# State-space layer of a hybrid decoder step: row reads, tap matmuls, PSUM banks and one DMA queue rearranged

## The diff under test

Six things are done.

- The reads of row tiles 0, 2 and 3 wait for one weight tile less than before; tiles 1 and 4 follow where tiles 0 to 2 were read, and the others follow the write of the last tile.
- `outputs(s)` is split into `taps_of(s)` and `states_of(s)`. Taps 0 and 1 now stand ahead of any wait for the scan, and taps of a later pair stand between the states of earlier ones.
- The turns of the four pairs go to three pairs of PSUM banks (4, 0, 4, 2), not one, and the sample's sums and turns to other banks.
- The last pair's turns stand ahead of the gate's first product, not within it.
- ScalarE's and VectorE's steps are put in a new order to match: `hi_out` comes later than the next gelu, and the first weight's low part (`los(g0)`) is made between the first two `lo_out`.
- The read of `wsh`, 4 MB, is issued by GpSimd, not by ScalarE.

```diff
@@ -111,7 +111,7 @@
 NB8 = NCH // NBK
 W_LAM, W_B, W_BT, W_MU = 1, 2, 3, 4
 SB_STATE, SB_TAPS = 1, 2
-YS_BANK, TURN_BANK, FIN_BANK, STATE_BANK, TURNED_BANK = 3, 2, 2, 5, 4
+YS_BANK, TURN_BANK, FIN_BANK, STATE_BANK = 5, 4, 2, 5
 
 INV2PI = 1.0 / (2.0 * math.pi)
 MAGIC = 12582912.0
@@ -414,7 +414,14 @@
             return (6, 2)[s % 2]
 
         turned_y = (ta[:, :, :].rearrange("p a t -> p (a t)")[:, 0:2 * SEQ], yr2[:, :, :].rearrange("p a t -> p (a t)"))
-        pair_ps = ps[:, TURNED_BANK:TURNED_BANK + 2, :].rearrange("p a (j t k) -> p t (a j) k", t=2, k=NCH)
+
+        def turned_bank(s):
+
+            return (4, 0, 4, 2)[s]
+
+        def pair_ps(s):
+
+            return ps[:, turned_bank(s):turned_bank(s) + 2, :].rearrange("p a (j t k) -> p t (a j) k", t=2, k=NCH)
 
         def pair_of(dst, s):
 
@@ -465,9 +472,9 @@
             sem("dec_" + n) for n in ("uv", "pt", "tr", "tr_a", "tr_d", "s", "max", "exp", "p_tr", "p_sb", "o", "o_sb", "rows",
                                       "logw", "w", "w_norm", "w_ps", "lat_ps", "fin", "of", "oh", "ol"))
         d_le = sem("dec_lat_rows")
-        r_in, RI_0 = [sem("s5_rows_in0"), sem("s5_rows_in1"), x_in[3], x_in[4]], [0, 0, 32, 16]
+        r_in, RI_0 = [sem("s5_rows_in0"), sem("s5_rows_in1"), x_in[3], x_in[4]], [0, 0, 16, 16]
         r_out, R_0 = [s_in, p_in], [64, 48]
-        r_w, r_wsh, r_tap, r_tsh, r_new, s_us = x_in[2], x_in[3], c_in, [x_in[4], c_in], g_in, g_tr
+        r_w, r_wsh, r_tap, r_tsh, r_new, s_us = x_in[2], gf_in, c_in, [x_in[4], c_in], g_in, g_tr
         RW_0, RWSH_0, RTAP_0, RTSH_0, RNEW_0, US_0 = 16, 16, 48, [48, 64], 240, 2
         y_tr, y_sb, y_out = sem("y_tr"), sem("y_sb"), sem("y_out")
         y_sa, YA_0 = s_y3, 0
@@ -830,14 +837,16 @@
                     sp.wait_ge(r_in[t % 4], RI_0[t % 4] + 16)
                 sp.dma_start(ush[:, place(t), :], dr_u[t].rearrange("g c i n -> (c i) g n")).then_inc(r_in[t % 4], 16)
 
+            sp.wait_ge(w_used, at["glu"] - 1)
+            for t in (0, 2, 3):
+                rows_in(t)
             sp.wait_ge(w_used, at["glu"])
-            for t in range(3):
-                rows_in(t)
+            rows_in(1)
+            rows_in(4)
             sp.wait_ge(s_us, US_0 + 1)
             sp.dma_start(dr_u[KD - 1].rearrange("g c i n -> (g c) (i n)"), ta[:, 1, 0:SEQ]).then_inc(r_out[1], 16)
-            for t in range(3, KD - 1):
+            for t in range(5, KD):
                 rows_in(t)
-            rows_in(KD - 1)
             sp.wait_ge(s_kd, 1)
             sp.dma_start(dr_k.rearrange("t g c e o -> (g c) t (e o)")[:, :, (L - 1) * GC:(2 * L - 1) * GC],
                          ktc.rearrange("p t j c -> p t (j c)")).then_inc(r_tap, 16)
@@ -1218,9 +1227,6 @@
                         if half == 1 and d == 0:
                             act.wait_ge(s_bp, 1)
                             act.dma_start(dr_w.rearrange("t g c i w -> (g c) t (i w)"), bp.rearrange("p t j r s -> p t (j r s)")).then_inc(r_w, 16)
-                        if half == 1 and d == 2:
-                            act.wait_ge(r_w, RW_0 + 16)
-                            act.dma_start(wsh[:, :, :], dr_w.rearrange("t g c i w -> (c i) (t g) w")).then_inc(r_wsh, 16)
                         if half == 1 and d == KD - 1:
                             run(rstc[:, 2 * QTR - 1:2 * QTR], epsc[:, 0:1], ACT.Sqrt)
                         if half == 1:
@@ -1309,7 +1315,7 @@
             def hi_out(s):
 
                 act.wait_ge(s_tp, s + 1)
-                run(pair_of(xh, s), pair_ps, ACT.Copy).then_inc(xh_rdy, 2)
+                run(pair_of(xh, s), pair_ps(s), ACT.Copy).then_inc(xh_rdy, 2)
 
             def new_high(t0, t1):
 
@@ -1324,19 +1330,19 @@
             act.wait_ge(r_out[0], R_0[0] + 16 * half)
             act.wait_ge(r_out[1], R_0[1] + 16 * half)
             gelu(0)
+            gelu(1)
             hi_out(0)
-            gelu(1)
             act.wait_ge(s_q5, 1)
             new_high(0, half)
-            hi_out(1)
             his(g0)
             gelu(2)
+            hi_out(1)
             new_high(half, half + 2)
-            hi_out(2)
             act.wait_ge(s_wb, 1)
             his(g0 + 1)
             gelu(3)
             new_high(half + 2, KD)
+            hi_out(2)
             hi_out(3)
             his(g0 + 2)
             his(g0 + 3)
@@ -2037,7 +2043,7 @@
             def lo_out(s):
 
                 dve.wait_ge(xh_rdy, GEN["glu"] + 2 * s + 2)
-                tt(pair_of(xl, s), pair_ps, pair_of(xh, s), ALU.subtract).then_inc(xl_rdy, 2)
+                tt(pair_of(xl, s), pair_ps(s), pair_of(xh, s), ALU.subtract).then_inc(xl_rdy, 2)
 
             def new_low(part):
 
@@ -2050,14 +2056,13 @@
             def first_tiles(step):
 
                 new_rows(step)
-                if step == 21:
+                if step == 25:
                     lo_out(0)
-                elif step == 25:
+                    los(g0)
                     lo_out(1)
 
             chunk_scan(own, tt, stmp, NPAIR, s_sc, s_xe, first_tiles)
             new_low(0)
-            los(g0)
             new_low(1)
             lo_out(2)
             los(g0 + 1)
@@ -2785,15 +2790,11 @@
                                      usm[:, 8 * t + 2 * q + h, :], start=False, stop=True, skip_group_check=True)
                 got.then_inc(s_x, 1)
 
-            def outputs(s):
-
-                pe.wait_ge(s_sc, 2 * s + 2)
+            def taps_of(s):
+
                 if s % 2 == 0:
                     pe.wait_ge(r_tsh[s // 2], RTSH_0[s // 2] + 16 * L)
-                if s == 1:
-                    pe.wait_ge(s_fe, 1)
-                    pe.wait_ge(s_y1, 1)
-                elif s >= 2:
+                if s >= 2:
                     pe.wait_ge(xn_rdy, XN["glu"] + 2 * s - 2)
                 bank = y_bank(s)
                 for q in range(QP):
@@ -2804,6 +2805,11 @@
                                      tsh[:, 8 * t + n, :, :].rearrange("p j c -> p (j c)"), start=q == 0, stop=False, skip_group_check=True)
                 if s == 3:
                     got.then_inc(s_wb, 1)
+
+            def states_of(s):
+
+                pe.wait_ge(s_sc, 2 * s + 2)
+                bank = y_bank(s)
                 for r in range(2):
                     for q in range(QP):
                         for h, e in ((0, 0), (1, 1), (0, 1), (1, 0)):
@@ -2815,10 +2821,13 @@
             def turned_rows(s):
 
                 pe.wait_ge(xn_rdy, XN["glu"] + 2 * s + 2)
-                if s >= 1:
-                    pe.wait_ge(xl_rdy, GEN["glu"] + 2 * s)
+                if s == 0:
+                    pe.wait_ge(s_fe, 1)
+                    pe.wait_ge(s_y1, 1)
+                if s == 2:
+                    pe.wait_ge(xl_rdy, GEN["glu"] + 2)
                 for j in range(L):
-                    got = turn(ps[:, TURNED_BANK + j // 4, j % 4 * P:j % 4 * P + P], turned_y[s % 2][:, j * P:j * P + P])
+                    got = turn(ps[:, turned_bank(s) + j // 4, j % 4 * P:j % 4 * P + P], turned_y[s % 2][:, j * P:j * P + P])
                 got.then_inc(s_tp, 1)
 
             def gate_part(j, k0, k1):
@@ -2855,17 +2864,21 @@
             for t in range(KD):
                 sample_inputs(t)
             sample()
-            for s in range(2):
-                outputs(s)
-                turned_rows(s)
-            outputs(2)
+            taps_of(0)
+            taps_of(1)
+            states_of(0)
+            taps_of(2)
+            states_of(1)
+            turned_rows(0)
+            taps_of(3)
+            states_of(2)
+            turned_rows(1)
+            states_of(3)
             turned_rows(2)
-            outputs(3)
+            turned_rows(3)
             pe.wait_ge(w_lo, g0 + 1)
             pe.wait_ge(s_q7, 2)
-            gate_part(0, 0, 2)
-            turned_rows(3)
-            gate_part(0, 2, KD - 2)
+            gate_part(0, 0, KD - 2)
             pe.wait_ge(s_q7, 3)
             gate_part(0, KD - 2, KD).then_inc(w_used, 1)
             pe.wait_ge(w_lo, g0 + 2)
@@ -3405,6 +3418,10 @@
             pool.wait_ge(r_new, RNEW_0 + 16)
 
 
+            pool.wait_ge(r_w, RW_0 + 16)
+            pool.dma_start(wsh[:, :, :], dr_w.rearrange("t g c i w -> (c i) (t g) w")).then_inc(r_wsh, 16)
+
+
             pool.wait_ge(s_sb, SB_STATE)
             half = kfree[:, 0:512].rearrange("p (r n b) -> p r n b", r=2, n=NPAIR)
             for i, dst in enumerate((carried, half)):
```

## The program it belongs to

```python
x_re = jnp.einsum('bngc,gpc->bngp', ug, bb_re)
x_im = jnp.einsum('bngc,gpc->bngp', ug, bb_im)
...
_, _, s_re, s_im = lax.associative_scan(combine, (l_re, l_im, x_re, x_im), axis=1)
y = (jnp.einsum('bngp,gcp->bngc', s_re, c_re.astype(f32))
     - jnp.einsum('bngp,gcp->bngc', s_im, c_im.astype(f32))).reshape(b_, n, D_MODEL)
y = jax.nn.gelu(y + d.astype(f32) * uf).astype(u.dtype)
out = (y @ w_glu_v) * jax.nn.sigmoid(y @ w_glu_g)
```

## The kernel as it stood

| quantity | value |
|---|---|
| time, median of 3 runs | 2021.81 us (2019.37 to 2024.6) |
| profiled execution | 2020.38 us, its span 2018.6 us |
| TensorE matmuls, busy | 1963.8 us, 97% of the span |
| VectorE busy | 1277.3 us, 63% |
| ScalarE busy | 820.3 us, 41% |
| mean granted clock of TensorE | 0.989 of full speed |

### Profiler output for the unedited kernel

The page is one execution under the profiler, slowest core; times in us unless marked ns, Lnnn a source line. Parts: engine busy times, 40 slices in busy tenths (PEclk is TensorE's granted clock), DMA queues, the critical chain, the costliest instruction groups (busy, mean ns, idle before and its releaser), DMA issues.

```text
span 2018.6 us, 41616 instructions
## 1 busy us (share of the span) xinstructions
PE 1963.8 (97%) x17604; PEld 1876.7 (93%) x17604; DVE 1277.3 (63%) x1771; ACT 820.3 (41%) x1244; POOL 129.8 (6%) x230
## 2 busy tenths in 40 slices
PE   8999999996999999999999999999989999999999
PEld 7999999986999999999999999997656799999998
DVE  5445476687469567476884856754774449667474
ACT  5222233332344345254462534454654244335252
POOL 3002002010000000000000000000047100000000
PEclk9999999998999999999999999999999999999999
DMA  7233224954342323224322232231247432323322
GB/s 151 84 101 87 82 85 114 277 116 90 96 133 78 115 85 126 84 86 123 108 85 84 90 120 84 76 107 44 57 123 207 146 94 85 126 84 112 98 74 74
DMA packets 261649, 211.55 MB, mean 105 GB/s; under 512 B 42373, under 2 KB 235427, under 8 KB 261475
## 3 DMA queue, kind: packets, MB, share of 16 engines
q1 hardware_dynamic: 248528, 187.52, 31.6%
q10 hardware_dynamic: 7330, 12.04, 1.9%
q0 software_dynamic: 5616, 9.49, 1.7%
HBM read 195.29 MB, written 10.33 MB: 102 GB/s over the span
## 4 chain that ended last, share of the span: by engine, by line
PE 86%; DVE 5%; issue 3%; ACT 3%; SPq 2%; DMA 1%; DVEq 0%; ACTq 0%
PE ps L2383 25%; PE ps L2454 25%; PE ps L2482 25%; PE ps L2396 2%; PE ps L2934 1%; PE ps L3040 1%; SPq L647 1%; PE ps L3073 1%; SPq L632 1%; PE ps L3196 1%; DVE stmp L691 1%; PE ps L2832 1%; PE ps L3017 1%; DVE xl L1613 1%; DMA ush<-s_u_rows 1%
## 5 line engine op out<-in xcount | busy, mean ns | idle before, releaser
L2383 PE MATMUL ps<-xh,wh 128*128 128x260 f32 x1088 | 286.9, 285 | 2.7 <-DVE xl L1613 1.4
L2383 PE MATMUL ps<-xl,wh 128*128 128x260 f32 x1088 | 283.7, 283 | 0.0
L2482 PE MATMUL ps<-xoh,wh 128*128 128x260 f32 x992 | 281.3, 284 | 1.3 <-DVE sq L1829 1.3
L2482 PE MATMUL ps<-xoh,wl 128*128 128x260 f32 x992 | 281.0, 283 | 0.0
L2482 PE MATMUL ps<-xol,wh 128*128 128x260 f32 x992 | 280.6, 283 | 0.0
L2454 PE MATMUL ps<-xh,wh 128*128 128x260 f32 x872 | 228.8, 284 | 0.6 <-DVE wl L1662 0.6
L1058 ACT ACTIVATE wh<-rw 128x1024 fp32r<-128x1024 f32 (+1 forms) x135 | 138.8, 1029 | 218.6 <-PE ps L2454 151.4
L2454 PE MATMUL ps<-xl,wh 128*128 128x260 f32 x872 | 226.9, 282 | 0.0
L2383 PE MATMUL ps<-xh,wl 128*128 128x260 f32 x1088 | 219.3, 283 | 0.0
L981 ACT ACTIVATE wh<-raw 128x1024 fp32r<-128x1024 f32 (+1 forms) x90 | 100.4, 1116 | 286.9 <-PE ps L2383 263.3
L2383 PEld LDWEIGHTS ps<-xh,wh 128*128 128x128 f32 x1088 | 205.6, 189 | 7.1 <-issue 4.1
(11 more groups left out here) (550 smaller groups left out, 4204.8 us busy)
## 6 DMA issues: line engine op xcount, KB each, us to landing
rw<-ffn_w_gate SPq DMA_DIRECT2D x33, 1024.0 KB, 5.5
rw<-ffn_w_up SPq DMA_DIRECT2D x33, 1024.0 KB, 8.0
rw<-ffn_w_down SPq DMA_DIRECT2D x12, 2048.0 KB, 7.8
raw<-ffn_w_gate SPq DMA_DIRECT2D x22, 512.0 KB, 3.9
raw<-ffn_w_up SPq DMA_DIRECT2D x22, 512.0 KB, 3.9
raw<-ffn_w_down SPq DMA_DIRECT2D x16, 704.0 KB, 4.8
rw<-ffn_w_down SPq DMA_DIRECT2D x6, 1536.0 KB, 6.5
cb<-cache_ckv SPq DMA_DIRECT2D x72, 128.0 KB, 3.8
```

The costliest lines, as they stand in the source:

```text
L2383: got = mm(ps[0:width, bank + half, 0:HALF], w[par_][:, k * width:k * width + width], src[:, k0 + k, half * HALF:half * HALF + HALF], star ...
L2482: got = mm(ps[:, bank + mat, T0], w[:, cols], src[:, j, k, :], start=first and k == 0 and m == 0 and s == 0, stop=k == 3 and m == 1, skip_ ...
```

## Timing with the edit

| | before | after |
|---|---|---|
| median of 9 runs each | 2020.65 us (2016.44 to 2024.6) | 2009.76 us (2006.39 to 2015.64) |
| profiled execution, its span | 2020.38 us, 2018.6 us | 2008.81 us, 2007.1 us |
| TensorE matmuls, busy | 1963.8 us, 97% | 1960.4 us, 98% |
| granted clock, mean | 0.989 | 0.993 |

The account below looks back on a forecast made before the run. TensorE was taken as the bound, except for waits around the state-space layer. 6.5 us from the earlier gate (scan 1 us earlier included) and removed turns, less 0.9 us for new waits: 2021.8 - 5.6 = 2016.2 us, range 2012.5 to 2019.8.

Parts of the forecast that it names:

- tens of microseconds of slack, worth nothing: Prepared matrices' read, moved to GpSimd's queue: claimed to have tens of microseconds of slack and to save nothing.
- The new order of taps, states and turns: After the scan: next pair's taps fill waits, only last states, gelu and turns follow; gate near 486.8, 5.5 us earlier.
- the turns within the gate: Gate stretch: the turns that stood within it (1.09 us) are gone, bringing 5.5 us to 6.5 us.
- The 0.9 us that the prediction took off for new waits: Back part, after the scan: new waits between the engines should keep some 0.9 us of the 6.5 us, an estimate.
- the estimate of 1 us: Front: three of eight row reads go out one weight tile earlier, less traffic by the last tile; scan starts 1 us earlier.
- The strongest way to the other side: TensorE's short waits keep its slow rate into the gate, doubling a roughly 12 us stretch: about 2028 us; slower: 0.08.
- That the gain reaches the end: After the gate: matmuls follow back to back, so the gain reaches the end, 2021.8 - 5.6 = 2016.2 us.

## Review

### Why the prediction was too small

The kernel became about 11 us faster, 2009.76 us; 5.6 us were forecast, 2016.2 us, within a range down to 2012.5 us. The direction and most of the parts were right; one part was left out of the sum. Up to the end of the first two gate tiles the traces show 11.7 us: 5.0 for the read that left ScalarE's queue, 5.5 for the new order, 1.2 for the earlier row reads.

**The main cause of the miss: the read of the prepared matrices was said to be worth nothing when moved to GpSimd's queue.** It was worth 4 to 5 us of the 11. Moved alone, it brought 2019.62 us to 2015.52 us; put back alone into the finished kernel, it cost 4.3 us (2014.03 us). The step that failed was the term "tens of microseconds of slack, worth nothing": it asked only when the read's data are needed (near 430 us, and they landed near 396), not what the issue does to the engine that makes it. Behind that 4 MB read, the next row write took 12.81 us to issue on ScalarE's queue, and ScalarE, which also splits TensorE's weights, stood still for it. After the change the same write is issued in 0.36 us. Without new split weights, TensorE stood idle for 2.7 us between 391 and 399 us, and its granted clock there averaged 0.65 of full speed; after the change it is busy for all of these 8 us at 1.00. That the data path is not to blame is shown twice: GpSimd's read moved the same 4 MB beside the same weight loads, and with ScalarE issuing the read in four pieces the kernel took 2008.45 us, with no long issue. The Trainium skill, Trainium Kernel Development and Optimization, section Key Constraints, says that issuing from several engines saves only the sequencer's issue time. The trace agrees: the read took 20.4 us on ScalarE's queue and 23.3 us on GpSimd's, and what was saved was issue time, 12.5 us of it, on the transfer behind the read.

**The new order of taps, states and turns: right in mechanism, and by the traces in size.** The prediction let taps of a later pair fill the waits for the scan, so that only one pair's states, gelu and turns follow it. Its sum gave 4.5 us up to the gate's start (without the earlier scan) and 1.1 us for the turns within the gate (with the earlier scan these terms add up to 6.6 us, where it has 6.5). The traces give 4.6 us (from the scan's start to the gate 51.2 us, before 55.8) and 0.9 us (12.5 us to 11.6). The 0.9 us that the prediction took off for new waits did not appear: the last pair's states start 0.05 us after the scan's last group, and the gelu and the turns follow with gaps of 0.04 us or less.

By time, however, the order alone showed only 1.8 and 3.1 us in two measurements; the first interval reaches from no gain to 4.6 us, the second ends at 5.9 us. With the read already off ScalarE's queue it showed 4.3 us between two sessions, 6 us by the ratios to before. In the traces of the order alone 1.2 to 1.4 us are lost again behind the attention layer's start. The granted clocks of all the executions point the same way: with the order alone they average 0.9878 and 0.9882 in the two measurements, and 0.9888 and 0.9885 before, although the traces show a higher clock in the changed stretch (0.84 from 425 to 500 us, 0.82 before). So these executions probably ran at a lower clock somewhere outside it, which fits a part of the difference; where, and whether the new order has a part in that, stays open.

**The earlier row reads: the estimate of 1 us was right, and the reason roughly.** They are worth 1.2 us by trace, from the kernel after against the same kernel with the row reads as before; the times of these two, 2009.76 and 2011.23 us in two sessions with ratios of 0.995 and 0.9951 to before, do not resolve it. The forecast reason was less traffic beside the last row tile. Its write did get shorter (3.6 us, before 5.3), the reads too (3.9 us in the median, before 5.3), and VectorE's eight scalings now run without a wait.

**The strongest way to the other side, slow matmuls that last into the gate and lengthen it by some 12 us, did not come.** TensorE's timeline of the kernel after:

```profile
453.00 5.77 PE L2804 MATMUL ps<-tsh,ush 128*64 128x128 f32 x64 [6.33 <-DMA tsh<-s_tap_rows]
461.75 1.98 PE L2817 MATMUL ps<-ctcw,xsr 64*64 64x128 f32 x64 [2.98 <-DVE xsr L740]
...
465.11 1.97 PE L2804 MATMUL ps<-tsh,ush 128*64 128x128 f32 x32 [1.38 <-ACT ta L1313]
```

The first 64 tap matmuls take 5.77 us, against 1.97 us for 32 later on, but they now stand in time in which TensorE waited for the scan anyway. From 468 to 493 us the granted clock is 1.00; it was 0.92 there before.

**That the gain reaches the end was right.** From the end of the first two gate tiles to GpSimd's zeroing for the attention layer all eight traces take 821.8 us.

### What to carry to other kernels

When a transfer moves from one queue to another, look at what stands behind it on the old queue and at what else that engine does: the slack of the data says nothing about the time that the issuing engine stands still. An issue row of 12.8 us among rows of 0.4 us on the same line is the sign, and it is found on the engine's own timeline, not in the chain of waits of the stage that uses the data. If the queue cannot be changed, cutting the large transfer into pieces did as well here: four of 1 MB, some 8 us apart, each landing in 6.5 us.

### What the runs showed of the hardware

- The cost of a large transfer fell on the next one: the 4 MB read was issued in 0.81 us, and the 256 KB write behind it in 12.81, 12.55, 13.02 and 13.30 us in the four traces with the whole read on ScalarE's queue. The read took 20.1 to 20.9 us to land there, and the write's issue ended 4.5 to 4.6 us before that each time. GpSimd took 2.76 us to issue the same read, which then landed after 22.7 to 23.3 us.
- Size in bytes alone doesn't decide it: the 4 MB write of the same matrices, issued on ScalarE's queue some 3 us ahead of another row write, took 13.0 us to land and held that next issue no longer than 0.38 us. By the access patterns the read goes in runs of 512 bytes and that write in runs of 4 KB. That the number of runs still to be moved decides would fit these rows and the four pieces, but no run varied it alone.
- The Trainium skill, Perfetto Trace Analysis, section DMA Instruction — HWDGE (DVE, Sync), says that an issue's row covers the wait for the descriptor generator and the generating, not the data movement, and that the transfer engines may begin before generation ends if the descriptors do not fit their buffer. The long issue of the next write agrees with such a wait; no run here shows the buffer itself.
- A gap of 2.7 us in TensorE's work came with more loss than its length: the granted clock averaged 0.65 over the 8 us around it and 0.92 over the next 8 us. In the three other traces with the whole read on ScalarE's queue, TensorE stood idle for 2.6 to 3.7 us there, and the clock averaged 0.79 to 0.81 and then 0.98 to 1.00, so the gap's length alone does not set the loss.
- Executions differ where the change does not reach: behind the start of the attention layer the traces took 689.5 us where the granted clock from 1300 to 1700 us was 1.00, and 699.9 us where it was 0.96.
